# Four weight blocks of a decoder item multiplied chunk by chunk

## What was changed

`conv`, `poolA` and `attA` call a new function in place of four calls of `project`. The banks are requested for all four blocks ahead of the first matmul, the landing of all four weight blocks is waited for, and then for each of the eight chunks the four blocks' matmuls are issued. Each block still counts its semaphore up at its last chunk. Number, shapes and order of accumulation of the matmuls of a block stay as they are; `merge`, the sample queries and the other products still go block by block.

```diff
+            def project_by_chunk(st, outs_, mine):
+
+                t, h = st.f["t"], h_step(st.f["t"], st)
+                for q in range(4):
+                    w.wait_ge(*w_landed(st.f["w"][q]))
+                for kc in range(KC):
+                    w.wait_ge(sem[("nmul", "dve")], h.at["dve"] + kc + 1)
+                    for q in range(4):
+                        i = pe.matmul(outs_[q], wgt(st.f["w"][q], kc), hT[:, kc, t.col:t.col + t.n], start=(kc == 0), stop=(kc == KC - 1))
+                        if kc == KC - 1:
+                            i.then_inc(mine, 1)
...
                 elif k == "conv":
                     t, n = f["t"], f["t"].n
-                    for q, (e, v) in enumerate((("act", 1), ("dve", 1), ("act", 2), ("dve", 5))):
-                        project(st, bank(st, q, e, at[e] + v)[:, 0:n], f["w"][q]).then_inc(mine, 1)
+                    project_by_chunk(st, [bank(st, q, e, at[e] + v)[:, 0:n] for q, (e, v) in
+                                          enumerate((("act", 1), ("dve", 1), ("act", 2), ("dve", 5)))], mine)
                 elif k == "poolA":
                     n = f["t"].n
-                    for q in range(4):
-                        project(st, bank(st, q, "act", at["act"] + q + 1)[:, 0:n], f["w"][q]).then_inc(mine, 1)
+                    project_by_chunk(st, [bank(st, q, "act", at["act"] + q + 1)[:, 0:n] for q in range(4)], mine)
...
                 elif k == "attA":
                     n = f["t"].n
-                    for q in range(4):
-                        e, v = ("act", q + 1) if q < 2 else ("dve", q - 1)
-                        project(st, bank(st, q, e, at[e] + v)[:, 0:n], f["w"][q]).then_inc(mine, 1)
+                    project_by_chunk(st, [bank(st, q, e, at[e] + v)[:, 0:n] for q, (e, v) in
+                                          enumerate((("act", 1), ("act", 2), ("dve", 1), ("dve", 2)))], mine)
```

## What the kernel has to compute

```python
def layer(x, ...):                    # two layers, D_MODEL = 1024
    h = rmsnorm(x, norm_g)
    z = h @ w_in                      # 1024 -> 11264
    hc, bc, cc, gc, hp, gp, q, ga, mc, mp, ma = split(z)
    u = cc * hc                       # gated short convolution, 3 taps
    conv_br = (bc * conv3(u) * silu(gc)) @ w_br_conv
    mixed = window_means(hp) - hp     # windows 2, 4, 8, 16: one for each group of 256
    pool_br = (per_group(mixed @ pool_w) * pool_scale * silu(gp)) @ w_br_pool
    p = softmax(q @ mem_k.T / 16)     # 4 heads of 256, 256 memory rows
    att_br = ((p @ mem_v) * silu(ga)) @ w_br_att
    merged = sigmoid(mc) * conv_br + sigmoid(mp) * pool_br + sigmoid(ma) * att_br
    return x + merged @ w_out
```

## The kernel as it stood

| | |
|---|---|
| time, median of 3 runs | 2167.05 us (2063.13 to 2213.94) |
| the profiled execution's own time | 2063.16 us |
| its span, slowest of 8 cores | 2061.4 us (2048.3 to 2061.4) |
| granted TensorE clock, by core | 0.975 to 0.983 |
| TensorE matmuls busy | 1924.8 us, 93% |
| VectorE busy | 1009.8 us, 49% |
| ScalarE busy | 607.8 us, 29% |
| GpSimd busy | 385.4 us, 19% |
| chain that ended last | TensorE 84%, DMA 5%, VectorE 4% |

### Profiler output for the unedited kernel

The page is one execution under the profiler, slowest core; times in us unless marked ns, Lnnn a source line. Parts: engine busy times, 40 slices in busy tenths (PEclk is TensorE's granted clock), DMA queues, the critical chain, the costliest instruction groups (busy, mean ns, idle before and its releaser), DMA issues.

```text
span 2061.4 us, 35177 instructions; the slowest of 8 cores (2048.3 to 2061.4 us)
## 1 busy us (share of the span) xinstructions
PE 1924.8 (93%) x11767; PEld 951.9 (46%) x11976; DVE 1009.8 (49%) x1861; ACT 607.8 (29%) x1268; POOL 385.4 (19%) x900
## 2 busy tenths in 40 slices
PE   4669999899999999999998999999999999989997
PEld 2335454444455444444444444444445545444443
DVE  2425565533355665633355665633355656553335
ACT  3424222211135412311136412311136422221112
POOL 1202223111121122311110122311111222321100
PEclk9879999999999999999999999999999999989999
DMA  9296888544457443554554643564463577864432
GB/s 180 56 171 107 135 136 145 107 73 72 92 82 135 73 82 54 90 85 80 87 129 109 158 82 55 77 99 82 72 102 62 104 133 129 157 97 72 72 52 87
DMA packets 111485, 204.70 MB, mean 99 GB/s; under 512 B 17104, under 2 KB 26064, under 8 KB 111056
## 3 DMA queue, kind: packets, MB, share of 16 engines
q0 software_dynamic: 85248, 169.91, 50.6%
q1 hardware_dynamic: 26064, 32.54, 5.5%
HBM read 358.50 MB, written 15.21 MB: 181 GB/s over the span
## 4 chain that ended last, share of the span: by engine, by line
PE 84%; DMA 5%; DVE 4%; issue 3%; ACT 2%; POOL 1%; DVEq 0%; SPq 0%; ACTq 0%; POOLq 0%
PE bank L619 56%; PE bank L610 26%; DMA wring<-w_in 2%; DMA wring<-w_kv 1%; DMA scr<-st_p 1%; PE bank L649 1%; DMA xT<-x_p 1%; DVE xT L926 1%; POOL wring L1105 1%; DVE scr L1011 1%; PE bank L738 1%; DVE hT L926 0%; DVE scr L1000 0%; DVE scr L1014 0%; DVE scr L973 0%
## 5 line engine op out<-in xcount | busy, mean ns | idle before, releaser
L619 PE MATMUL bank<-hT,wring 128*128 128x512 bf16 (+1 forms) x6892 | 1323.4, 345 | 33.1 <-DMA wring<-w_in 15.2
L619 PEld LDWEIGHTS bank<-hT,wring 128*128 128x128 bf16 x7040 | 598.6, 99 | 687.6 <-issue 54.7
L1105 POOL DMA_DIRECT2D wring<-w_in x352 | 187.8, 548 | 780.3 <-PE bank L610 547.4
L888 ACT ACTIVATE scr<-bank 128x512 f32<-128x512 f32 (+1 forms) x240 | 125.3, 522 | 550.4 <-PE bank L619 548.7
L1077 DVE TENSOR_TENSOR scr<-bank,scr 128x512 f32<-128x512 f32 (+1 forms) x160 | 95.6, 597 | 276.8 <-PE bank L610 276.8
L610 PE MATMUL bank<-aC,wring 128*128 128x512 bf16 (+2 forms) x757 | 143.9, 334 | 6.6 <-DMA wring<-w_kv 6.0
L1075 DVE TENSOR_TENSOR scr<-bank,scr 128x512 f32<-128x512 f32 (+1 forms) x80 | 47.7, 597 | 162.5 <-PE bank L610 154.9
L610 PE MATMUL bank<-aA,wring 128*128 128x512 bf16 (+1 forms) x630 | 126.6, 341 | 0.5
L610 PE MATMUL bank<-aP,wring 128*128 128x512 bf16 (+1 forms) x624 | 125.8, 341 | 0.8
L610 PE MATMUL bank<-mgR,wring 128*128 128x512 bf16 (+1 forms) x628 | 115.6, 341 | 1.1 <-DVE xT L1088 0.5
L961 DVE TENSOR_TENSOR scr<-bank,scr 128x512 f32<-128x512 f32 (+1 forms) x80 | 47.6, 596 | 117.5 <-PE bank L619 117.5
(11 more groups left out here) (125 smaller groups left out, 1594.7 us busy)
## 6 DMA issues: line engine op xcount, KB each, us to landing
wring<-w_in POOLq DMA_DIRECT2D x352, 256.0 KB, 5.7
mgR<-ck POOLq DMA_DIRECT2D x32, 512.0 KB, 8.3
mgR<-cv POOLq DMA_DIRECT2D x32, 512.0 KB, 8.2
xT<-x_p SPq DMA_DIRECT2D x8, 1024.0 KB, 14.4
wring<-w_kv POOLq DMA_DIRECT2D x32, 256.0 KB, 9.8
wring<-w_bc POOLq DMA_DIRECT2D x32, 256.0 KB, 4.9
wring<-w_bp POOLq DMA_DIRECT2D x32, 256.0 KB, 5.4
wring<-w_ba POOLq DMA_DIRECT2D x32, 256.0 KB, 5.4
```

What stands on the lines that cost most here:

```text
L619: ins_ = pe.matmul(out, wgt(block_no, kc), hT[:, kc, t.col:t.col + t.n], start=(kc == 0), stop=(kc == KC - 1))
L888: a.activation(out=sg[:, 0:n], in_=bk(st, 0)[:, 0:n], func=AF.Sigmoid).then_inc(mine, 1)
L1105: g.dma_start(out=wring[:, issued % RING, 0:src.shape[1]], in_=src).then_inc(dsem["W%d" % (issued % RING)], 16)
```

## Timing with the edit

Run time went up by 11.8%.

The change makes the kernel slower: 2307.3 us (2305.3 to 2399.4, 4 runs) beside 2115.1 us (2063.1 to 2213.9, 4 runs). The ratio is 1.1179, 95% interval 1.1152 to 1.1206; on 2063 us that is 243 us. The ratios here leave out executions in which one die ran at a lower clock, which is why a median can lie well above the profiled execution.

A forecast was written before the change was run, and what follows sets the result against it. TensorE was taken to bound the kernel (1924.8 of 2061.4 us). Waits in attention (30 + 14), convolution (24) and pooling (16) sum to 84 us, less a few gained: 2063 + 80 = 2143 us, range 2095 to 2190.

The forecast's parts named there:

- Slower by over 2%, for want of banks: Whole kernel: TensorE waits for banks or operands that ScalarE and VectorE free late, 84 us in sum; chance 0.80.
- The clock: TensorE's matmuls: the change keeps every matmul and its rate, so the sum held no us for them.
- The size of each wait: Per item: attention 2.1 us with seven banks, about 1 with eight; convolution 1.5 and pooling 2.3 with seven.
- The range of places: Waits at attention (30 us seven banks, 14 eight), convolution (24) and pooling (16) with seven; eight-bank convolution has slack.
- The few us to be gained: Where an item follows the normalisation chunk by chunk: a few us saved against the 84 us of waiting.
- The way to the other side: Burst runs without gaps, products and background work between items cover later ends: about 20 us of waiting, 2080 us.

## Review

### Why the prediction was right in direction and wrong in size

**The main cause.** The 243 us come from two halves of one edit. An item claims four of seven or eight PSUM banks before it starts, and gives its own four back only at its end, so that ScalarE and VectorE empty them in a burst while TensorE stands ahead of the next item. With the early claim alone the kernel took 2144.7 us (ratio 1.0352), with the late hand-over alone 2144.5 (1.0350), with both 2307.3 (1.1179), so 98 of the 243 us come only with both. On cores with every matmul recorded, TensorE waited 167 us more (121.8 to 289.0) and took 74 us more for the same matmuls (1939.3 to 2013.5), because the granted clock fell (0.98 to 0.94).

**Slower by over 2%, for want of banks: right.** The readers named were the right ones. In attention TensorE waited for the exponentials 11 times, 35.8 us, and for the product on VectorE 11 times, 36.4 us. In convolution it waited for the bank of VectorE's fifth operation 14 times, 38.3 us, in pooling for the windowed sums 12 times, 35.2 us. VectorE's own busy time did not rise (1009.8 and 1002.4 us). It was never short of throughput, only of an early start.

**The clock: a term that was left out.** The sum priced waiting only and took the matmuls at the rate they had. Behind a wait of 2.87 us an attention item took 8.44 us in place of 7.07, and with convolution alone changed an item behind 2.8 us of waiting took 8.75 in place of 7.07. The mean granted clock of the first convolution stage went from 0.99 to 0.91. That is 74 us in all, close to a third of the loss, and a term that the forecast had at nothing.

**The size of each wait: too small.** For an attention item with seven banks 2.1 us were forecast and 2.9 measured, with eight banks 1 and 1.5 to 2.1 in the second pass; for the convolution item behind the sample item 1.5 and about 2.8. The times at which readers finish were forecast well: the exponentials at 5.6 us behind the item (measured 5.5, 183.55 less 178.06), VectorE's fifth operation at 4.1 (measured 4.0, 365.76 less 361.75), and the pooling product at 5.5 behind the last prompt item (measured 5.4, its first weight load at 430.85 less 425.42). What was mis-sized is the other end. The forecast let the next item start and wait only at the matmul that writes the late bank, 0.6 us into an attention item and 0.4 us into a convolution item; the code claims all four ahead of the first. In attention that is the whole miss, since the first weight load comes 0.11 us behind the reader (183.55 to 183.66). In convolution it came 0.65 us behind (365.76 to 366.41). The forecast had no such term. The trace shows what fills this time: TensorE's queue takes its waits one by one, and behind the wait for the fifth operation (passed at 365.85) stand five more, for another bank and the four weight blocks, passed at 365.96, 366.06, 366.17, 366.28 and 366.38. They come evenly, as waits already met would, and take about 0.1 us each.

**The range of places: too narrow.** The sum took steady items only. In the first attention pass an item waits for all four weight blocks before it multiplies any: 20.9 us for the weights at one place where it was 15.2, and 7.7 us at another where there was no such wait. In the third pass the early outputs' normalisation holds VectorE, and the two attention items behind it waited 7.9 and 7.5 us for VectorE where they had waited 3.5 and 3.4. Convolution with eight banks, forecast at nothing, took about 9 us longer in each pass. The waiting forecast was 84 us, the waiting measured 167: in attention 74 where 44 were forecast, in convolution 57 where it was 24, in pooling 35 where it was 16 (TensorE not busy in these stages, core 1 before, core 6 after).

**The few us to be gained: not seen.** Following the normalisation chunk by chunk should have returned a little. No stage that the edit touches is shorter, so whatever was gained lies under these losses; it was not measured by itself.

**The way to the other side.** The forecast's strongest counter-case had products and background work cover the late ends, and the kernel end at 2080 us. That cover (about 2.8 us of other work between two attention items) is there and was already counted. The waits it was to cover were measured ahead of the next item in spite of it. With attention alone changed the kernel already took 2162.2 us (ratio 1.0449), with convolution alone 2150.9 (1.0400), with pooling alone 2117.9 (1.0238).

### What to carry to other kernels

How long a PSUM bank is held is part of the cost of an order of matmuls. Blocks one behind the other claim banks late and return them early; side by side they hold four for the whole item, and here the early claim and the late return each cost 3.5% by themselves and 11.8% together. Before interleaving accumulation groups, write for each bank when its reader ends and when the next item claims it, add the wait for the claim and the time that the waits queued behind it take, and price the matmuls behind each wait at the rate that rows show there, not at the steady one. Total busy shares (VectorE 49%) say nothing about this.

### What the runs showed of the hardware

- A wait can cost more than its idle time. In the first convolution stage of the changed kernel, behind the wait of 2.99 us, the first five weight loads take 1.01 us; from 347.35 to 350.33 us they come 0.43 us apart, and then eight take 1.61 us. 0.43 us for 512 columns is the 1.2 GHz level, 0.216 us the 2.4 GHz one. So the slow stretch begins over 1 us into the item and ends within it. TensorE's weight loads there (start us, us, line, count, idle before):

```profile
346.06 1.01 PEld L630 LDWEIGHTS bank<-hT,wring 128*128 128x128 bf16 x5
...
348.20 0.15 PEld L630 LDWEIGHTS bank<-hT,wring 128*128 128x128 bf16 x1 [0.27 <-issue]
348.63 0.15 PEld L630 LDWEIGHTS bank<-hT,wring 128*128 128x128 bf16 x1 [0.28 <-issue]
349.05 0.15 PEld L630 LDWEIGHTS bank<-hT,wring 128*128 128x128 bf16 x1 [0.28 <-issue]
...
350.33 1.61 PEld L630 LDWEIGHTS bank<-hT,wring 128*128 128x128 bf16 x8 [0.27 <-issue]
```

- Shorter waits mostly left the clock alone. With the early claim alone, of five attention items behind 1.73 to 1.94 us of waiting four took 7.07 us and one 8.75, and all five behind 2.29 to 2.51 us took 8.72 to 8.86. In the changed kernel (core 6) the attention items of the second pass behind 1.49 to 2.07 us took 7.07, but one in the third pass behind 2.00 us took 8.75, and a convolution item behind 1.85 us 8.65. The Trainium skill (TensorE: Matmul & The Clock Gate, A second HAM failure mode: psum-queue depth-cycling) says that such small idles between groups of matmuls can make the clock go back and forth between its two levels; the trace agrees: the spacing of the weight loads above goes from 0.2 to 0.43 us and back within one item, and all such stretches together are 74 us here.
- Changing the bank with every matmul costs TensorE nothing: 7.07 us for an item in either order, when it had not waited.
- How soon TensorE starts behind the reader of a bank depended on the waits still queued behind that one. With none left the first weight load came 0.12 us behind the end of the attention product (core 6, 1287.06 to 1287.18); with five left it came 0.53 us behind (1252.03 to 1252.56), and behind VectorE's fifth operation 0.65 us (365.79 to 366.44). In the trace each of these wait instructions ends about 0.1 us behind the one before.
